# Stick-breaking attention: values products of 128 columns, and the triangular sums first in each step

**Profiler page.** The page is one execution under the profiler, slowest core; times in us unless marked ns, Lnnn a source line. Parts: engine busy times, 40 slices in busy tenths (PEclk is TensorE's granted clock), DMA queues, the critical chain, the costliest instruction groups (busy, mean ns, idle before and its releaser), DMA issues.

```text
span 2980.6 us, 36188 instructions
## 1 busy us (share of the span) xinstructions
PE 2870.9 (96%) x13519; PEld 2235.7 (75%) x13536; DVE 1507.4 (51%) x1789; ACT 947.7 (32%) x1536; POOL 803.3 (27%) x498
## 2 busy tenths in 40 slices
PE   6999999999999999999999999999999999999998
PEld 5888885666577776778888888887787777877766
DVE  6454556644543336454334444333426665377764
ACT  4322226655600003231212211122224444254441
POOL 5312203422333331113332332331121111221225
PEclk8999999999999999999999999999999999999999
DMA  5200100000111111001111111111201001000023
GB/s 191 92 22 22 43 8 15 22 21 19 66 49 47 43 44 36 29 15 57 43 49 49 46 46 49 48 43 43 85 23 37 16 22 26 11 6 6 16 102 118
DMA packets 166337, 128.57 MB, mean 43 GB/s; under 512 B 19264, under 2 KB 150048, under 8 KB 165968
## 3 DMA queue, kind: packets, MB, share of 16 engines
q1 hardware_dynamic: 164816, 118.55, 13.2%
q10 hardware_dynamic: 1408, 8.50, 0.7%
HBM read 114.20 MB, written 12.65 MB: 43 GB/s over the span
## 4 chain that ended last, share of the span: by engine, by line
PE 86%; DVE 7%; ACT 2%; issue 1%; DMA 1%; POOL 1%; SPq 0%; ACTq 0%; DVEq 0%; POOLq 0%
PE ps L753 21%; PE ps L754 20%; PE ps L755 20%; PE ps L2854 2%; PE ps L2570 2%; PE ps L2694 2%; PE ps L2561 2%; PE ps L665 1%; PE ps L2492 1%; PE ps L2553 1%; PE ps L2462 1%; PE ps L2749 1%; DVE max_parts L2116 1%; PE ps L2950 1%; PE ps L2951 1%
## 5 line engine op out<-in xcount | busy, mean ns | idle before, releaser
L753 PE MATMUL ps<-NH,w_high 128*128 128x512 f32 (+2 forms) x1992 | 771.1, 387 | 13.8 <-POOL w_low L1111 8.0
L754 PE MATMUL ps<-NL,w_high 128*128 128x512 f32 (+2 forms) x1992 | 772.8, 388 | 0.0
L755 PE MATMUL ps<-NH,w_low 128*128 128x512 f32 (+2 forms) x1992 | 769.5, 386 | 0.0
L1109 POOL CAST w_high<-w_raw 128x1024 fp32r<-128x1024 f32 x193 | 208.9, 1082 | 1939.3 <-PE ps L755 1166.8
L1111 POOL TENSOR_TENSOR w_low<-w_raw,w_high 128x1024 fp32r<-128x1024 f32 x193 | 481.8, 2496 | 15.5
L753 PEld LDWEIGHTS ps<-NH,w_high 128*128 128x128 f32 x1992 | 376.4, 189 | 101.6 <-issue 10.7
L755 PEld LDWEIGHTS ps<-NH,w_low 128*128 128x128 f32 x1992 | 376.7, 189 | 76.8
L754 PEld LDWEIGHTS ps<-NL,w_high 128*128 128x128 f32 x1992 | 375.8, 189 | 77.3
L858 DVE TENSOR_TENSOR hT<-hT,ps 128x1024 f32<-128x1024 f32 x168 | 205.0, 1221 | 227.5 <-PE ps L755 227.5
L753 PE MATMUL ps<-act_high,w_high 128*128 128x512 f32 x352 | 141.5, 402 | 2.9 <-DVE act_low L1997 2.9
L755 PE MATMUL ps<-act_high,w_low 128*128 128x512 f32 x352 | 139.2, 396 | 0.0
(11 more groups left out here) (410 smaller groups left out, 5261.5 us busy)
## 6 DMA issues: line engine op xcount, KB each, us to landing
w_raw<-in_w_in SPq DMA_DIRECT2D x69, 512.0 KB, 3.8
w_raw<-in_w_up SPq DMA_DIRECT2D x44, 512.0 KB, 3.8
w_raw<-in_w_out SPq DMA_DIRECT2D x24, 512.0 KB, 3.4
w_raw<-in_w_down SPq DMA_DIRECT2D x22, 512.0 KB, 3.7
w_raw<-in_w_xkv SPq DMA_DIRECT2D x8, 512.0 KB, 5.6
x_in<-in_x SPq DMA_DIRECT2D x8, 512.0 KB, 9.2
residual_spill<-hT SPq DMA_DIRECT2D x1, 4096.0 KB, 13.6
hT<-residual_spill ACTq DMA_DIRECT2D x1, 4096.0 KB, 13.1
```

The lines of the kernel that those rows point to most:

```text
L753: nc.tensor.matmul(o, wh, xh, start=start, stop=False)
L754: nc.tensor.matmul(o, wh, xl, start=False, stop=False)
L755: return nc.tensor.matmul(o, wl, xh, start=False, stop=stop)
L1109: nc.gpsimd.tensor_copy(WH[slot][:, :], w_raw[slot][:, :]).then_inc(w_high, 1)
```

**Old kernel.**

| | before |
|---|---|
| time, median of 3 runs | 2984.74 us (2984.05 to 2985.86) |
| profiled execution, span | 2980.6 us |
| mean granted clock of TensorE | 0.986 |
| TensorE matmul busy | 2870.9 us (96%) |
| TensorE weight loads busy | 2235.7 us (75%) |
| VectorE busy | 1507.4 us (51%) |
| ScalarE busy | 947.7 us (32%) |
| GpSimd busy | 803.3 us (27%) |
| first and last values product (L2570) | 461.0 to 790.7 us |

**Computes.**

```python
def stick_breaking(q, k, v):
    # A[t,s] = sigmoid(z_ts) * prod_{s<j<t} (1 - sigmoid(z_tj)), z = q.k / sqrt(d)
    ...
        z = jnp.einsum('bhqd,bshd->bhqs', qblk, kf)
        mask = kpos[None, :] < tq[:, None]
        log_keep = jnp.where(mask, jax.nn.log_sigmoid(-z), 0.0)
        after = lax.cumsum(log_keep, axis=3, reverse=True) - log_keep
        a = jnp.where(mask, jnp.exp(jax.nn.log_sigmoid(z) + after), 0.0)
        return jnp.einsum('bhqs,bshd->bhqd', a, vf)
```

**Change tried.** The values tile is now laid out as three groups of 64 columns, the values of head 0, zeros, and the values of head 1, so that 128 neighbouring columns hold one head's values beside zeros. Each values product has 128 columns and writes all 128 partitions; both heads accumulate into the same region. In each step TensorE issues the sums of unit n first, then the scores of unit n+2, then the product of unit n-2.

```diff
-            vS = sb("vS", [P, NT, P], F32, s)
...
+        vS = nc.alloc_sbuf_tensor_at("sb_values", [P, NT, MW], F32, offset=shift_at)
...
+            link(nc.vector.memset(vS[:, :, HD:P], 0.0))
...
-                    nc.vector.tensor_copy(vS[:, :, :].rearrange("p a b -> p (a b)"), pair[SB.slot(J + 3)])\
+                    nc.vector.tensor_copy(vS[:, :, :].rearrange("p t (s d) -> p t s d", s=3)[:, :, 0:3:2, :],
+                                          pair[SB.slot(J + 3)].rearrange("p (t s d) -> p t s d", s=2, d=HD))\
                         .then_inc(job_free[SB.slot(J + 3)], 1)
...
-                        nc.tensor.matmul(pair[SB.slot(J + 4)][r0:r0 + HD, half * HALF + c0:(half + 1) * HALF],
-                                         vS[:, j, r0:r0 + HD], aS[n % 3][:, c0:HALF], start=(step == 0),
-                                         stop=(j == 0), skip_group_check=True).then_inc(s_pv, 1)
+                        nc.tensor.matmul(pair[SB.slot(J + 4)][:, half * HALF + c0:(half + 1) * HALF],
+                                         vS[:, j, r0:r0 + P], aS[n % 3][:, c0:HALF], start=(step == 0 and h == 0),
+                                         stop=(j == 0 and h == 1), skip_group_check=True).then_inc(s_pv, 1)
...
                     for n in range(24 + 2):
-                        if n < 22:
+                        if n == 0:
+                            scores(2)
+                            wait_bank(pe, SB, i, U + 3)
+                            busy(bank[SB.bank(U + 3)], 8)
+                        if n < 24:
+                            sums(n)
+                        if 0 < n < 22:
                             scores(n + 2)
                         if n == 2:
                             wait_freed(pe, SB, i, J + 3)
                         if n >= 2:
                             products(n - 2)
-                        if n == 0:
-                            wait_bank(pe, SB, i, U + 3)
-                            busy(bank[SB.bank(U + 3)], 8)
-                        if n < 24:
-                            sums(n)
```

**After the run.** The kernel now needs 1.2% more time.

The kernel takes 3021.88 us (median of 4 runs, 3021.53 to 3022.82) against 2984.39 us for the kernel before in the same series: a ratio of 1.0125, 95% interval 1.0111 to 1.0140, 37.5 us more. The profiled execution has a span of 3021.0 us and a mean granted clock of 0.984.

A forecast was written before the change was run, and what follows sets the result against it. TensorE was taken to set the stick-breaking stage's pace, then the wait for VectorE's low part: 16 us on full-width steps, 5 us on narrower ones, a microsecond of set-up, together about 20 us more: 3004 us, range 2984 to 3030 us.

The forecast's parts named there:

- the term for the full-width steps: Stick-breaking stage: 3.3 us a step against 2.97, 0.33 us more on 48 full-width steps, 16 us.
- TensorE set the pace before: Stick-breaking stage: TensorE at nine tenths or more in those slices, a full-width step taking 2.97 us.
- narrow products cost it loads that don't run ahead: Load side idles 0.36 and 0.81 us around the 64-column product; 128 columns should save about 0.3 us per full step.
- the saved TensorE time would turn into a wait for VectorE: Sums first: scores of unit n+2 wait behind sums of n, which wait for n's low part; 4.23 us latency uncovered.
- a pair of full-width steps takes 6.2 us bare: Sums and scores 1.97 us plus latency 4.23 us: 3.10 us a step, 3.6 us with the slowed cast; 3.3 us taken.
- the 48 narrower steps: Stick-breaking steps below full width: an estimated 0.1 us more each, 5 us in all.
- The way to the other side: Latency shrinks under the new phase, most of 0.3 us kept on 96 steps: 2965 us; chance of faster 0.16.
- setting up the values tile: Set-up of the new values tile: a microsecond more.

**Why the prediction was right.**

The forecast was 3004 us, slower by 20 us, with a range of 2984 to 3030 us; measured were 3021.9 us, slower by 37.5 us. Direction and mechanism held, one term of the sum was too small. That the term for the full-width steps came out nearly right is in part luck, as told below.

**The main cause.** In stick-breaking attention each unit of work goes from TensorE (scores) through ScalarE and VectorE (softplus, split into a high and a low part) back to TensorE (triangular sums). The change issues the scores only two units ahead of the sums where the loop before, read from one sums to the next, had them three units ahead. A latency of 4.24 us in the mean of the full-width units, that had been covered, then stands in the loop: in 84 of 96 units the sums begin within 0.1 us of the end of the low part, against 16 before, and two full-width steps read from the trace take 6.83 us. The number that shows it: with the change kept and only the scores issued three units ahead again, the kernel took 2968.28 us instead of 3021.88 us.

**That TensorE set the pace before, and that narrow products cost it loads that don't run ahead.** Right. With the 128-column products alone the kernel took 2968.67 us against 2984.42 us, 15.8 us less. A full-width step fell from 2.77 to 2.41 us, where 0.3 us had been forecast. The Trainium skill, page "TensorE: Matmul & The Clock Gate", section "Step-by-step: what each phase is for", says that weight loads are pulled ahead of running matmuls if row groups don't conflict or the background buffer is the target. The trace agrees for products of 128 columns: in the kernel with these alone the product's load starts at 499.84 us, 0.23 us ahead of its matmul and beside the scores' last one. Beside a 64-column product the load side is idle for 0.36 and 0.81 us, which that passage doesn't cover; why is not shown.

**That the saved TensorE time would turn into a wait for VectorE.** Right. The load side's wait for the low part grew from 11.0 to 88.7 us. The wide products, worth 15.8 us in the old order, took only 7.4 us off the new one (3029.24 us with the order alone, 3021.88 us with both), and a part of these 7.4 us can be the clock, which was at half for longer with the order alone.

**That a pair of full-width steps takes 6.2 us bare, and up to 7.2 us where GpSimd's accumulation falls together with VectorE's cast; 3.3 us a step taken.** About right. One pair read from the trace took 6.83 us, 3.41 us a step, with a cast of 1.13 us that began while an accumulation ran and ended 0.29 us behind it. The mean full-width step was 3.16 us. But its counterpart before was taken from a single step of 2.97 us, and the mean was 2.77 us, so that the forecast step and its counterpart were each 0.1 to 0.2 us high. That the difference, 0.39 us against 0.33 us forecast, came out nearly right is luck: the two errors cancel. The Trainium skill, page "SBUF — State Buffer", section "SBUF: two separate sides", calls the port pair that VectorE and GpSimd share an exclusive lock, held for the whole instruction. The trace agrees: this cast ended 0.29 us behind the accumulation, and so did the cast of 1.41 us in the kernel before (503.37 against 503.08 us). With the accumulation cut to 32 columns the mean cast of 512 columns fell from 521 to 427 ns, the mean subtraction from 853 to 693 ns, and the kernel from 3021.88 to 3012.02 us. So the collisions were worth 9.9 us, and the bare latency most of the loss. They are not new: before, a full-width unit's cast and subtraction took 763 and 692 ns in the mean, after 521 and 853 ns; the order moved them and no longer covered them.

**That the 48 narrower steps would cost 0.1 us each, 5 us in all.** This is the term that was mis-sized: they cost 20.3 us, 0.42 us each in the mean, more than the full-width ones together (17.3 us). It had been put as an estimate, without a row. The rows show why it is no small term. For a unit of 256 columns in the kernel after (matmul of the mask, low part, first load of its sums):

```profile
462.20 0.23 PE L2545 MATMUL ps<-masks 128*128 128x128 bf16 x1
...
464.65 0.83 DVE L1836 TENSOR_TENSOR sb_soft_low<-xS,sb_soft_high 128x256 fp32r<-128x256 f32 x1
...
465.54 0.29 PEld L2555 LDWEIGHTS ps<-sb_soft_high,neg_tri_r 128*128 128x128 f32 x1 [0.27 <-DVE sb_soft_low L1836]
```

Its latency is 3.05 us. Over all units it is 2.81 us at 256 columns against 4.24 us at 512: half the width took off a third. The work of TensorE that has to cover it shrinks faster, and in these steps the sums and the product are narrower than the unit whose scores are under way. In the run with the wide products alone, whose order covers the latency, a step with sums of 256 columns took 1.96 us; after, 2.67 us. The steps of 256 columns alone make 13.9 of the 20.3 us; those of 384 columns lost 0.26 us each, those of 128 columns 0.15 us.

**The way to the other side, that the latency shrinks under the new phase and most of the gain stays (2965 us).** The first half happened, by little: the mean latency fell from 4.36 to 4.24 us at 512 columns and from 3.33 to 2.81 us at 256. It would have had to become short enough to be covered again, and it did not, so the gain was lost.

**That setting up the values tile takes a microsecond.** Nothing of it is seen in the time before the stage: the first values product starts at 460.3 us, 0.7 us earlier than before.

**The granted clock** was not in the forecast. It fell to half for 3.4 us in each pass of the kernel after, behind waits for VectorE's low part. With filler matmuls in these waits it stayed at full speed in the stage, whose passes became 2.6 us shorter together, and the kernel took 3022.69 us, against 3021.88 us. Since the clock outside the stage was at half for 9.6 us more in that run's profile, the total can't show a gain of this size; by the profile the halved stretches cost 2.6 us of the 37.5.

What stays open: why weight loads are late beside a 64-column product, and which of ScalarE and VectorE holds back the remaining full-width steps with wide products and the longer lead, where 25.9 us of waits for the low part and 16.8 us of unexplained load-side idle time are left. Neither was tried.

**What to carry to other kernels.**

In a software-pipelined loop over several engines, write the order of one engine as a cycle before judging a reordering: here a swap that looks like "sums before scores" is a lead of one unit less, and the price is the round trip through the other engines minus the work that the shorter lead still covers. Price that at every tile width and don't put the narrow ones at a guess: here a step lost 0.39 us at 512 columns, 0.26 at 384, 0.87 at 256 and only 0.15 at 128, where half of the units had been waiting for their low part before as well. And take apart changes that come in pairs: here one half was worth 16 us, and the other half cost 45 us.

**What the runs showed of the hardware that was not expected.**

- A float32 product of 128 weight columns was no slower than one of 64: the median matmul took 566 ns against 564 ns, and though its weight load took 191 ns instead of 134 ns, the kernel was 15.8 us faster over 96 products. The narrow ones had left load-side idle time before and behind them (0.36 and 0.81 us; with wide ones 0 and 0.24 us).
- TensorE's granted clock fell to half, 1.2 GHz, for 3.4 us in each pass, in the first pass right behind two waits for VectorE, of 0.85 and 0.61 us, in neighbouring steps. With the order of the change and the narrow products it was 0.50 over ten microseconds (460 to 470 us). Seven filler matmuls in each pass kept it at full speed in the stage. That bought 2.6 us there, for 13.7 us at half clock, since a latency on other engines set the pace, and nothing in the kernel's time.
- VectorE's subtraction with two inputs in SBUF is held up by GpSimd as its cast is: at 384 columns its mean was 922 ns beside the whole accumulation and 559 ns beside one of 32 columns.
